# A Mamba-2 skip term D x moved from diagonal matrix products on TensorE to GpSimd and VectorE

**Profile.** How to read it: one execution, slowest core, us unless ns; L and a number is a source line. 1 busy time by engine, 2 the same in 40 slices (tenths; PEclk the granted TensorE clock), 3 DMA queues, 4 the chain that set the end, 5 groups by cost and what they waited for, 6 DMA issues and landing times.

```text
span 1744.4 us, 29848 instructions; the slowest of 8 cores (1723.0 to 1744.4 us)
## 1 busy us (share of the span) xinstructions
PE 1376.7 (79%) x8910; PEld 708.3 (41%) x9074; DVE 1018.8 (58%) x1634; ACT 795.1 (46%) x1559; POOL 552.8 (32%) x752
## 2 busy tenths in 40 slices
PE   2888989776787888658687888977787888989695
PEld 1444545333333444334343444433343444544343
DVE  3576776553576877413257887734457787735343
ACT  3565565341255665301135666522245666533211
POOL 4132344211423334301113334543313234454301
PEclk9999999988998999889899999998899999999897
DMA  9797978863589698489968254387757355367754
GB/s 193 132 176 135 152 136 152 169 197 123 150 173 145 117 139 146 122 166 242 214 184 170 51 103 90 97 287 225 257 144 160 60 97 98 110 209 242 252 183 167
DMA packets 73573, 277.46 MB, mean 159 GB/s; under 512 B 13882, under 2 KB 21050, under 8 KB 52154
## 3 DMA queue, kind: packets, MB, share of 16 engines
q0 software_dynamic: 26176, 187.25, 53.4%
q1 hardware_dynamic: 47242, 88.31, 15.9%
HBM read 360.37 MB, written 54.03 MB: 238 GB/s over the span
## 4 chain that ended last, share of the span: by engine, by line
PE 42%; DMA 25%; DVE 12%; issue 10%; ACT 6%; POOL 2%; SPq 2%; DVEq 1%; ACTq 0%; POOLq 0%; another core or an unknown queue 0%
PE psb L106 36%; DMA ssm_s<-s_h0n 6%; DMA slab<-wcat 5%; PE psb L105 4%; DVE cacc L134 3%; DMA slab<-wb 3%; PE psb L109 2%; DMA s_xin<-spx 2%; DMA s_h0n<-sts 2%; SPq L156 2%; DMA slab<-cv 2%; DVE MT L134 1%; DMA slab<-ck 1%; ACT E L121 1%; DMA s_p<-spx 1%
## 5 line engine op out<-in xcount | busy, mean ns | idle before, releaser
L106 PE MATMUL psb<-hT,slab 128*128 128x512 bf16 x2509 | 605.1, 391 | 49.1 <-DVE gtmp L134 20.0
L106 PEld LDWEIGHTS psb<-hT,slab 128*128 128x128 bf16 x2560 | 250.6, 100 | 336.2 <-issue 82.6
L134 DVE SCALAR_TENSOR_TENSOR cacc<-cext,cwT,cacc 128x512 f32<-128x512 f32 x288 | 238.3, 835 | 25.5 <-ACT cext L121 4.2
L124 POOL TENSOR_TENSOR xdd<-xdt,ecd 128x512 bf16<-128x512 bf16 x64 | 70.4, 1101 | 341.6 <-ACT hst_b L121 185.2
L106 PE MATMUL psb<-slab,hT 128*128 128x512 bf16 x504 | 134.3, 416 | 48.8 <-ACT chist L121 23.9
L121 ACT ACTIVATE gt<-psb 128x512 f32<-128x512 f32 x96 | 56.4, 596 | 199.1 <-PE psb L106 199.0
L134 DVE SCALAR_TENSOR_TENSOR MT<-E,CBm 128x512 bf16<-128x512 f32 x128 | 96.6, 771 | 65.2 <-ACT E L121 64.8
L106 PE MATMUL psb<-ysT,slab 128*128 128x512 bf16 x498 | 118.2, 393 | 5.0 <-DMA slab<-wb 3.8
L124 DVE TENSOR_TENSOR s_h0n<-s_h0n,psb 128x512 f32<-128x512 f32 x64 | 42.8, 684 | 103.8 <-POOL s_h0n L124 75.4
L124 POOL TENSOR_TENSOR s_h0n<-s_h0n,s_cdg 128x512 f32<-128x512 f32 x64 | 68.7, 1081 | 104.7 <-ACT s_h0b L121 104.6
L106 PEld LDWEIGHTS psb<-slab,hT 128*128 128x128 bf16 x512 | 51.7, 105 | 122.1 <-issue 80.0
(11 more groups left out here) (312 smaller groups left out, 2523.8 us busy)
## 6 DMA issues: line engine op xcount, KB each, us to landing
slab<-wcat POOLq DMA_DIRECT2D x84, 1024.0 KB, 13.1
slab<-wb POOLq DMA_DIRECT2D x62, 1024.0 KB, 8.1
wb<-wcat POOLq DMA_DIRECT2D x16, 1024.0 KB, 16.4
s_h0n<-sts SPq DMA_DIRECT2D x64, 256.0 KB, 5.2
ssm_s<-s_h0n SPq DMA_DIRECT2D x64, 256.0 KB, 5.9
xt<-xp SPq DMA_DIRECT2D x22, 512.0 KB, 8.7
slab<-ck POOLq DMA_DIRECT2D x8, 1024.0 KB, 12.4
slab<-cv POOLq DMA_DIRECT2D x8, 1024.0 KB, 13.2
```

The costliest lines, as they stand in the source:

```text
L106: return self.e.matmul(out, lhsT=lhsT, rhs=rhs, start=start, stop=stop)
L124: return Dry() if self.e is None else self.e.tensor_tensor(out=out, in0=in0, in1=in1, op=op)
L134: return Dry() if self.e is None else self.e.scalar_tensor_tensor(out=out, in0=in0, scalar=scalar, in1=in1, op0=op0, op1=op1)
```

**Starting point.**

| what | value |
|---|---|
| time, median of 3 runs | 1750.17 us (1746.35 to 1753.77) |
| the profiled execution: its own time | 1745.94 us |
| the profiled execution: span of its slowest core | 1744.4 us |
| granted clock, both dies | 0.929, 0.926 |
| PE busy | 1376.7 us (79%) |
| DVE (VectorE) busy | 1018.8 us (58%) |
| ACT (ScalarE) busy | 795.1 us (46%) |
| POOL (GpSimd) busy | 552.8 us (32%) |
| chain that ended last | PE 42%, DMA 25%, DVE 12%, issue 10%, ACT 6%, POOL 2% |
| xdt product on DVE, 64 times | 683 ns median |
| xdd product on POOL, 64 times | 1042 ns median |
| copy of a transposed tile by ACT (B_tm) | 0.59 us |

**Task.**

```python
y_diag = jnp.einsum('bcgqk,bcgrqk,bckgrp->bcqgrp', CB, Lmat, xdt)
states = jnp.einsum('bckgn,bckgr,bckgrp->bcgrpn', Bc, decay_out, xdt)
...
y_off = jnp.einsum('bcqgn,bcgrpn,bcqgr->bcqgrp', Cc, h_prev, jnp.exp(acs))
y = (y_diag + y_off).reshape(b, L, G, R, P)
...
y_ssm = y_ssm + d_skip.astype(jnp.float32).reshape(SSD_GROUPS, SSD_HPG, 1) * xs.astype(jnp.float32)
y_ssd = _rmsnorm(y_ssm * jax.nn.silu(z_ssd), ssd_norm_w)
```

**Modification.** The eight diagonal products of a chunk are gone, and with them the two diagonal matrices and their setup. ScalarE copies the transposed x from PSUM to SBUF (`x_tm`, bf16, two buffers), which frees the bank. GpSimd forms from it xdt (formerly VectorE), then xdd as before, then, after the state's decay, xD = x times D in float32 (two buffers). VectorE adds xD to t1 in one more operation before the gating. The first product into the `yd` bank now starts it. The sample part is changed alike: there VectorE still forms xdt from PSUM, ScalarE copies x, GpSimd forms xD, and VectorE adds it while it takes `yd` out of PSUM, which ScalarE did before.

```diff
-    def dve_setup(e):
...
-        e.tt(diag_hi.a(0, [128, 16], [1, 128]), ident_b.a(0, [0, 16], [1, 128]), D_hi.a(0, [1, 16], [0, 128]), ALU.mult)
-        e.tt(diag_lo.a(0, [128, 16], [1, 128]), ident_b.a(0, [0, 16], [1, 128]), D_lo.a(0, [1, 16], [0, 128]), ALU.mult).then_inc(*mark("diag"))
...
-    def dve_xdt(e, t, s):
+    def act_xT(e, t, s):
+        key = ("xT", t, s)
+        e.wait_ge(*at("xD", *prev_s(t, s, 2)))
...
+        e.wait_ge(*filled(*key))
+        e.act(x_tm[s % 2].a(0), pb[bd.of(*key)].a(0, [1, 512]), AF.Copy).then_inc(*free(*key))
+
+    def pool_x(e, t, s):
         g, j = divmod(s, 4)
-        key = ("xT", t, s)
+        x = x_tm[s % 2].a(0, [64, 8], [1, 64])
         e.wait_ge(*at("dtv", t))
+        e.wait_ge(*freed("xT", t, s))
         e.wait_ge(*filled("yd", *prev_s(t, s, 2)))
-        e.wait_ge(*at("xdd", *prev_s(t, s, 2)))
-        e.wait_ge(*filled(*key))
-        e.tt(xdt[s % 2].a(0, [64, 8], [1, 64]), pb[bd.of(*key)].a(0, [64, 8], [1, 64]), dtv.a(j * 32 + g * 8, [1, 8], [0, 64]),
-             ALU.mult).then_inc(*free(*key))
-
-    def pool_xdd(e, t, s):
-        g, j = divmod(s, 4)
+        e.tt(xdt[s % 2].a(0, [64, 8], [1, 64]), x, dtv.a(j * 32 + g * 8, [1, 8], [0, 64]), ALU.mult).then_inc(*mark("xdt", t, s))
         e.wait_ge(*freed("cum", t))
-        e.wait_ge(*freed("xT", t, s))
+        e.wait_ge(*at("xdt", t, s))
...
+    def pool_xD(e, t, s):
...
+        e.tt(xD[s % 2].a(0, [64, 8], [1, 64]), x_tm[s % 2].a(0, [64, 8], [1, 64]), D_bc.a(g * 8, [1, 8], [0, 64]), ALU.mult).then_inc(*mark("xD", t, s))
...
     def pe_chunk(e, t, s):
...
-        for c in range(4):
-            for part, dg in enumerate((diag_hi, diag_lo)):
-                e.mm(pf[b].a(c * 128, [1, 128]), xc[g % 2].a(c * 512 + j * 128, [1, 128]), dg.a((g * 4 + c) * 128, [1, 128]), c + part == 0, False, shared=True)
...
-        e.wait_ge(*freed("xT", t, s))
+        e.wait_ge(*at("xdt", t, s))
...
     def dve_y(e, t, s):
...
+        e.wait_ge(*freed(*yd))
+        e.wait_ge(*at("xD", t, s))
+        e.tt(t1.a(0), t1.a(0), xD[s % 2].a(0), ALU.add).then_inc(*mark("yx", t, s))
...
     def act_slot(e, t, g, j):
         s = g * 4 + j
+        if j < 3:
+            act_xT(e, t, s + 1)
...
                 act_z(e, t, g + 1, 2)
+                act_xT(e, t, s + 1)
                 act_z(e, t, g + 1, 3)
...
     def dve_slot(e, t, g, j):
         s = g * 4 + j
         dve_state(e, t, s)
-        if j < 3:
-            dve_xdt(e, t, s + 1)
         dve_y(e, t, s)
...
     def pool_slot(e, t, g, j):
         s = g * 4 + j
         if j < 3:
-            pool_xdd(e, t, s + 1)
+            pool_x(e, t, s + 1)
         if s < 15:
             pool_hsd(e, t, s + 1)
+        if j < 3:
+            pool_xD(e, t, s + 1)
...
             if g < 3:
-                pool_xdd(e, t, s + 1)
+                pool_x(e, t, s + 1)
+                pool_xD(e, t, s + 1)
             next_slab(e, "AP%d" % g, t)
```

More of the change, by code:

```diff
@@ L209, in build @@
     pscT_d, cwT_d, cbT_d, snwT_d = din("pscT", 128, 8), din("cwT", 128, 96), din("cbT", 128, 24), din("snwT", 128, 16)
-    dtb_d, alog_d, dskT_d = din("dtb", 1, 32), din("alog", 1, 32), din("dskT", 128, 16)
+    dtb_d, alog_d, dsk_d = din("dtb", 1, 32), din("alog", 1, 32), din("dsk", 1, 32)
     y_p_d, y_s_d = dout("y_p", 2048, 1024), dout("y_s", 128, 1024)
@@ L242, in build @@
     dtb_bc, A_bc = sb.alloc("dtb_bc", 32, F32), sb.alloc("A_bc", 32, F32)
-    D_fm = sb.alloc("D_fm", 16, F32)
-    D_hi = sb.alloc("D_hi", 16, BF16)
-    diag_hi, diag_lo = sb.alloc("diag_hi", 2048, BF16), sb.alloc("diag_lo", 2048, BF16)
+    D_bc = sb.alloc("D_bc", 32, F32)
+    at_D = sb.ptr
+    x_tm, xD = sb.ring("x_tm", 512, BF16, 2), sb.ring("xD", 512, F32, 2)
+    spare = sb.alloc("spare", 512, F32)
+    at_end_D = sb.ptr
     wgrp, dtw = sb.alloc("wgrp", 2048, BF16), sb.alloc("dtw", 256, BF16)
@@ L249, in build @@
     ssq, rr = sb.alloc("ssq", 16, F32), sb.alloc("rr", 8, F32)
-    D_lo = ssq
     phist, chist = sb.alloc("phist", 8 * 15, F32), sb.alloc("chist", 24 * 3, F32)
@@ L468, in sp_setup @@
     def sp_setup(e):
-        for t_, d_ in ((pscT, pscT_d), (cwT, cwT_d), (cbT, cbT_d), (snwT, snwT_d), (D_fm, dskT_d)):
+        for t_, d_ in ((pscT, pscT_d), (cwT, cwT_d), (cbT, cbT_d), (snwT, snwT_d)):
             e.dma(t_.a(0), d_.a(0)).then_inc(*mark("params_in", by=16))
-        for t_, d_, n_ in ((dtb_bc, dtb_d, 32), (A_bc, alog_d, 32)):
+        for t_, d_, n_ in ((dtb_bc, dtb_d, 32), (A_bc, alog_d, 32), (D_bc, dsk_d, 32)):
             e.dma(t_.a(0), bass.AP(d_.h, 0, [[0, 128], [1, n_]])).then_inc(*mark("params_in", by=16))
@@ L730, in act_silu @@
         if g < 4 and (t, g) >= (0, 2):
-            e.wait_ge(*filled("yd", *((t, (g - 2) * 4 + 3) if g >= 2 else (t - 1, (g + 2) * 4 + 3))))
+            e.wait_ge(*filled("xT", *((t, (g - 2) * 4 + 3) if g >= 2 else (t - 1, (g + 2) * 4 + 3))))
         if g >= 4 and t:
@@ L920, in pe_xT @@
         i.then_inc(*full(*key))
-    def dve_xdt(e, t, s):
+    def act_xT(e, t, s):
+        key = ("xT", t, s)
+        e.wait_ge(*at("xD", *prev_s(t, s, 2)))
+        if t == 1 and s < 2:
+            e.wait_ge(*at("xD", "s", 2 + s))
+        e.wait_ge(*filled(*key))
+        e.act(x_tm[s % 2].a(0), pb[bd.of(*key)].a(0, [1, 512]), AF.Copy).then_inc(*free(*key))
+    def pool_x(e, t, s):
         g, j = divmod(s, 4)
-        key = ("xT", t, s)
+        x = x_tm[s % 2].a(0, [64, 8], [1, 64])
         e.wait_ge(*at("dtv", t))
+        e.wait_ge(*freed("xT", t, s))
         e.wait_ge(*filled("yd", *prev_s(t, s, 2)))
-        e.wait_ge(*at("xdd", *prev_s(t, s, 2)))
-        e.wait_ge(*filled(*key))
-        e.tt(xdt[s % 2].a(0, [64, 8], [1, 64]), pb[bd.of(*key)].a(0, [64, 8], [1, 64]), dtv.a(j * 32 + g * 8, [1, 8], [0, 64]),
-             ALU.mult).then_inc(*free(*key))
-    def pool_xdd(e, t, s):
-        g, j = divmod(s, 4)
+        e.tt(xdt[s % 2].a(0, [64, 8], [1, 64]), x, dtv.a(j * 32 + g * 8, [1, 8], [0, 64]), ALU.mult).then_inc(*mark("xdt", t, s))
         e.wait_ge(*freed("cum", t))
-        e.wait_ge(*freed("xT", t, s))
+        e.wait_ge(*at("xdt", t, s))
         e.wait_ge(*filled("st", *prev_s(t, s, 2)))
@@ L938, in pool_xdd @@
              ALU.mult).then_inc(*mark("xdd", t, s))
+    def pool_xD(e, t, s):
+        g = s // 4
+        if (t, s) == (0, 0):
+            e.wait_ge(*at("params_in"))
+        e.wait_ge(*freed("xT", t, s))
+        e.wait_ge(*at("yx", *prev_s(t, s, 2)))
+        if t == 1 and s < 2:
+            e.wait_ge(*freed("syd", 2 + s))
+        e.tt(xD[s % 2].a(0, [64, 8], [1, 64]), x_tm[s % 2].a(0, [64, 8], [1, 64]), D_bc.a(g * 8, [1, 8], [0, 64]), ALU.mult).then_inc(*mark("xD", t, s))
     def pool_hsd(e, t, s):
@@ L953, in pe_chunk @@
         e.wait_ge(*room)
-        e.wait_ge(*at("diag"))
-        for c in range(4):
-            for part, dg in enumerate((diag_hi, diag_lo)):
-                e.mm(pf[b].a(c * 128, [1, 128]), xc[g % 2].a(c * 512 + j * 128, [1, 128]), dg.a((g * 4 + c) * 128, [1, 128]), c + part == 0, False, shared=True)
         key = ("yo", t, s)
@@ L967, in pe_chunk @@
                 h8 = half * 4 + hh
-                i = e.mm(pf[b].a(h8 * 64, [1, 64]), MT[s % 4 * 2 + half].a(hh * 128, [1, 128]), xdt[s % 2].a(h8 * 64, [1, 64]), False, True, shared=True)
+                i = e.mm(pf[b].a(h8 * 64, [1, 64]), MT[s % 4 * 2 + half].a(hh * 128, [1, 128]), xdt[s % 2].a(h8 * 64, [1, 64]), h8 == 0, True, shared=True)
         i.then_inc(*full("yd", t, s))
@@ L998, in dve_y @@
         e.tt(t1.a(0), pf[bd.of(*yd)].a(0), t1.a(0), ALU.add).then_inc(*free(*yd))
+        e.wait_ge(*freed(*yd))
+        e.wait_ge(*at("xD", t, s))
+        e.tt(t1.a(0), t1.a(0), xD[s % 2].a(0), ALU.add).then_inc(*mark("yx", t, s))
     def dve_gated(e, t, s):
         g, j = divmod(s, 4)
-        e.wait_ge(*freed("yd", t, s))
+        e.wait_ge(*at("yx", t, s))
         e.wait_ge(*freed("zs", t, g, j))
@@ L1345, in act_seam @@
         act_decay(e, t, 0, 1)
+        act_xT(e, t, 0)
         act_decay(e, t, 1, 0)
@@ L1352, in dve_seam @@
             sample_done(e, t - 1)
-        if t == 0:
-            dve_setup(e)
         if new:
@@ L1381, in dve_seam @@
         dve_decay(e, t, 0, 0)
-        dve_xdt(e, t, 0)
         dve_decay(e, t, 0, 1)
@@ L1411, in pool_seam @@
         pool_hsd(e, t, 0)
-        pool_xdd(e, t, 0)
+        pool_x(e, t, 0)
+        pool_xD(e, t, 0)
     def pe_slot(e, t, g, j):
@@ L1622, in dve_slot @@
             dve_dT(e, t, g * 2 + 1)
-            if g < 3:
-                dve_xdt(e, t, s + 1)
             if g == 0:
@@ L2123, in __init__ @@
             sb.ptr = R2
+            self.x_tm, self.xD = [over("x_tm", "s_x_tm%d" % i, 512, BF16, i * 1024) for i in range(2)], [over("xD", "s_xD%d" % i, 512, F32, i * 2048) for i in range(2)]
             self.xdt, self.xdd, self.yd = sb.ring("s_xdt", 512, BF16, 2), sb.ring("s_xdd", 512, BF16, 2), sb.alloc("s_yd", 512, F32)
@@ L2154, in __init__ @@
```

(37 more changed lines are left out.)

**Forecast.** No single engine was taken to hold the scan's end; the chain of waits changes hands within each slot. Terms -14 - 8 + 4 + 27 = +9 us gave 1759 us, range 1734 to 1784 us.

**Outcome.** The kernel now needs 3.0% more time.

The changed kernel took 1799.49 us (median of 4 runs, 1797.45 to 1812.29) against 1749.34 us for the kernel before (4 runs). The ratio is 1.0302, 95% interval [1.0257, 1.0347], so 45 to 61 us more. All ratios here are formed without the runs in which the cores of a die ran disturbed (at a lower clock than the other die's).

What follows compares the result with a forecast made beforehand.

Steps and rivals of the forecast that it cites:

- GpSimd gets two products of 1.04 us a chunk, in time it has: In the scan's chunks, GpSimd's two new products fit its idle time; no cost counted for holding GpSimd.
- terms outside GpSimd: Apart from TensorE's saving: xdt product swapped for a sum, PSUM bank freed, copy on ScalarE; together -4 us.
- The stretch of VectorE: VectorE operations with both operands in SBUF stretch beside GpSimd's products: 1.5 us a chunk, 96 us in all; +27 us.
- The trade of xdt for the sum: VectorE gives up the xdt product and gets one sum from SBUF of the same 0.7 us; forecast at nothing.
- TensorE's saving: Eight diagonal products a chunk removed, 29 us of TensorE for 64 chunks, half counted on the path: -14 us.
- The bank held by xdt: TensorE no longer waits for xdt to leave the PSUM bank; such waits total some 13 us: -8 us.
- ScalarE's copy: Added copy of 0.6 us a chunk on ScalarE, 38 us in all, a tenth on the path: +4 us.

**Why the forecast had the direction and missed the size.**

**Main cause.** The change costs 53 us (1.0302, [1.0257, 1.0347]) mainly because GpSimd got two more products a chunk, 156 us of work. With these products cut to 32 of 512 columns in 14 of the 16 chunks of a tile and all else of the change kept, the ratio was 1.0056: 43 of the 53 us were gone. Two ways lead from GpSimd to the end.

- *The queue.* The convolution's heads, the pooling window and the state's decay stand behind the new products in GpSimd's program. With memsets of about equal length in place of the products, so that GpSimd read next to nothing, the change still had a ratio of 1.0236 [1.0163, 1.0308]. Two memset pairs a chunk added to the kernel before, with nobody waiting for their result, made it 3.2% slower [1.0289, 1.0357]. So the queue is enough for most of the loss.
- *The reads.* VectorE's operations with two SBUF inputs stretch beside a GpSimd product. Real products in place of the memsets took the kernel before from 3.2% to 4.9% [1.0449, 1.0530]. In the changed kernel they show in the time from one chunk's `yv` to the next one's: from the second to the third chunk of a group it was 1.20 us longer than before, 0.37 us with memsets and 0.19 us with narrow products.

Which of the two ends the waits in the changed kernel itself is another matter, and its trace points to the reads. In one chunk of the third tile the pair of MT products took 2.98 instead of 1.28 us, and TensorE's wait for the convolution's PSUM bank that follows grew from 2.98 to 5.68 us. With the reads gone the queue took over: all such waits came to 76.1 us in the changed kernel, to 63.5 with memsets and to 42.1 before. So the two run side by side, each partly hidden by the other.

VectorE's operations before and after by group (columns: busy us, mean ns | idle before); first the kernel before:

```profile
L134 DVE SCALAR_TENSOR_TENSOR cacc<-cext,cwT,cacc 128x512 f32<-128x512 f32 x288 | 238.3, 835 | 25.5 <-ACT cext L121 4.2 <-DVE cacc L134 0.9
L134 DVE SCALAR_TENSOR_TENSOR MT<-E,CBm 128x512 bf16<-128x512 f32 x128 | 96.6, 771 | 65.2 <-ACT E L121 64.8 <-issue 0.3
L124 DVE TENSOR_TENSOR yv<-t,szs 128x512 bf16<-128x512 f32 x64 | 59.7, 933 | 8.2 <-DVE t L124 7.3
...
L124 DVE TENSOR_TENSOR xdt<-psb,dtv 128x512 bf16<-128x512 bf16 x64 | 43.8, 684 | 15.1 <-PE psb L109 15.1
```

and the changed kernel:

```profile
L134 DVE SCALAR_TENSOR_TENSOR cacc<-cext,cwT,cacc 128x512 f32<-128x512 f32 x288 | 241.2, 845 | 27.1 <-ACT cext L121 5.5 <-DVE cacc L134 1.0
L134 DVE SCALAR_TENSOR_TENSOR MT<-E,CBm 128x512 bf16<-128x512 f32 x128 | 114.7, 913 | 73.5 <-ACT E L121 73.5
L124 DVE TENSOR_TENSOR yv<-t,szs 128x512 bf16<-128x512 f32 x64 | 65.8, 1029 | 7.9 <-DVE t L124 6.8 <-ACT chist L121 0.2
L124 DVE TENSOR_TENSOR t<-t,xD 128x512 f32<-128x512 f32 x64 | 56.1, 877 | 11.8 <-DVE t L124 11.8
```

**The step that failed: "GpSimd gets two products of 1.04 us a chunk, in time it has."** It put the time that the products hold GpSimd at nothing; that measured some 31 us of the end, with the reads taken out. A second miss, in the terms outside GpSimd, is told below. It was read from the busy share, 58.78 of 155 us in the third tile. But GpSimd's idle time was not free time: it came before the inputs of a slot were there, and then a chain of its products and copies ran with others waiting at its end. Waits over the whole span (columns: us in total, times, longest), before:

```profile
ACT hst_b L121 <- DVE hst L124: 75.2, 42, 4.2
...
PE psb L106 <- ACT chist L121: 42.1, 19, 4.1
...
PE psb L106 <- DVE xdt L124: 12.5, 14, 2.5
...
ACT chist L121 <- POOL cext L137: 7.9, 8, 2.3
...
PE psb L106 <- DVE dT L134: 2.1, 3, 0.8
```

and after:

```profile
ACT hst_b L121 <- DVE hst L124: 90.9, 32, 5.4
PE psb L106 <- ACT chist L121: 76.1, 17, 6.4
...
PE psb L106 <- DVE dT L134: 14.1, 3, 4.9
...
DVE dT L134 <- POOL tb L124: 13.4, 7, 2.4
...
ACT chist L121 <- POOL cext L137: 10.3, 12, 2.0
...
PE psb L106 <- POOL xdd L124: 9.7, 14, 0.9
```

TensorE's waits for the freeing of the convolution's bank went from 42.1 to 76.1 us (63.5 us with memsets, 49.2 with narrow products). With memsets the queue shows in them directly: ScalarE waited 18.9 us for GpSimd's `cext`, against 7.9 before. In the changed kernel that was only 10.3 us, while ScalarE's waits for VectorE's state update, which stands behind the stretched MT pair, rose from 75.2 to 90.9 us (71.0 with memsets). VectorE's waits for the pooling window went from nothing to 13.4 us, and TensorE's for `dT` behind it from 2.1 to 14.1 us (8.6 with narrow products). The forecast had no term for the queue. With the reads out it is some 31 us in the changed kernel, by the run with memsets less the one with narrow products (1.0236 - 1.0056 = 1.8% of 1749 us).

**The stretch of VectorE, forecast at +27 us: real, with its working too large.** I reckoned 1.5 us a chunk, 96 us of VectorE's time. By the two lists the means rose by 142 ns for MT (128 operations), 96 for yv (64) and 10 for cacc (288), and the new sum took 877 ns against some 691 undisturbed: 18.2 + 6.1 + 2.9 + 11.9 = 39 us. Much of the new products' time fell beside operations that read PSUM, which keep their length: `t<-psb,t` took 690 to 693 ns in all 64 cases before and after. On the path the reads came to some 12 us on top of the queue (1.0302 against 1.0236, whose intervals overlap), or 13 by the step from the second to the third chunk of a group, 0.83 us longer than with memsets, 16 times. What they would cost without the longer queue was not measured; it may be more, as the queue hides part of it, so the 27 us themselves are neither shown nor refuted. The Trainium skill, "SBUF — State Buffer", section "Who interferes with whom", says that a VectorE instruction with two SBUF inputs contends with a GpSimd instruction that reads SBUF and not with one that only writes. The traces agree: in the kernel before with added memsets, 26 MT products of one core that ran beside memsets and no other GpSimd operation took 685 ns in the mean, against 693 with GpSimd idle and 1156 beside its products.

**The trade of xdt for the sum, forecast at nothing: +12.6 us in one step of four.** "The same 0.7 us" left out that the sum depends on the one before it (another 0.18 us) and reads two SBUF operands, so that it stretches itself. From the first to the second chunk of a group it took 9.54 us with the sum left out and 10.85 with it; before, with xdt there, 10.06.

**TensorE's saving, forecast at -14 us: right.** The diagonal products left out of the kernel before gave -19 us, interval [-27, -11]. That the changed kernel has this gain in full was not tested.

**The bank held by xdt, forecast at -8 us: wrong.** TensorE's 12.5 us of waits for VectorE's xdt went, but in the changed trace it waits 9.7 us for GpSimd's xdd and 2.5 us for its xdt, waits that the kernel before did not have on these tiles or under 1 us of them. One wait was traded for another. **ScalarE's copy, +4 us**, was not measured by itself.

**All terms outside GpSimd but TensorE's saving, forecast at -4 us: some +29 us.** These are the trade, the bank and the copy together. The kernel with narrow products has the diagonal products' saving and still took 10 us more than the kernel before, where the saving alone gave 19 us less. If the saving counts in full, the difference of 29 us is theirs, with what narrow products still cost; if it does not, they cost less, but at least the 10 us. With the full saving they make the larger part of the miss: 33 us beyond their forecast, against 16 for GpSimd's products (43 us, forecast 27); with no saving at all in the changed kernel it would be 14. How the 29 us divide among sum, copy and new waits stays open; 15 of them lie in the scans.

**The lower clock.** TensorE's granted clock fell from 0.929 and 0.926 on the two dies to 0.911 and 0.912, and the mean of the 128x512 projection products rose from 391 to 400 ns. After an idle time of 5.68 us in the third tile the granted clock was 0.50, the lower of the two levels (1.2 GHz), and the first product took 0.59 instead of 0.38 us. On cores with complete traces TensorE was busy for 1365 to 1374 us when only the diagonal products were left out, and for 1388 to 1398 us in the changed kernel, some 23 us more for the same other work. How much of that lay on the path was not separated. It isn't what the 43 us are: with narrow products the clock was nearly as low (0.912 and 0.919) and the ratio 1.0056. It may be part of the 29 us.

**Open.** About 17 us of the 53 lie outside the scans. The passage from the first tile's scan to the second's took 214.5 us before, in the median over cores, and was 6 to 8 us longer in all kernels with added work on GpSimd, the narrow one too, and 3 us longer in the one without diagonal products. The cause wasn't isolated.

**What to carry to other kernels.**

An engine's idle share doesn't say that work can be put on it. Ask what stands behind the new work in that engine's program, and whether others wait for it: here operations of 0.2 us behind 2 us of products freed a PSUM bank. Then ask what runs beside it: GpSimd work that reads SBUF stretches VectorE's operations with two SBUF inputs, here a pair from 1.28 to 2.98 us beside two products. Cheap to test ahead: put the load alone on the kernel as it is, once as memsets and once as reading products; here that cost 3.2% and 4.9%, more than TensorE's saving could give (1.1%). And price the rest of a change by itself, here by the kernel with the moved work made tiny against the kernel with only the removed work gone: that rest, put at less than nothing, was some 1.6%.

**What the runs showed of the hardware.**

Not expected: a GpSimd product of 512 columns also took longer beside VectorE, the other way round. xD had a median of 1486 ns and a minimum of 1035, xdd rose in the median from 1042 to 1243. A memset of 512 columns took 0.52 us in bf16 and in float32 alike, and neither it nor the VectorE operation beside it stretched. A product of 32 columns took 0.24 us at the least and 0.69 us in the median in the place of xD, where VectorE is at its sum and `yv`, both with two SBUF inputs.
